# Spread rows over three passes, modulation products in the norm gap, norms scaled by two tiles in a two-layer encoder kernel

**Profile.** How to read it: one execution, slowest core, us unless ns; L and a number is a source line. 1 busy time by engine, 2 the same in 40 slices (tenths; PEclk the granted TensorE clock), 3 DMA queues, 4 the chain that set the end, 5 groups by cost and what they waited for, 6 DMA issues and landing times.

```text
span 1473.3 us, 25439 instructions
## 1 busy us (share of the span) xinstructions
PE 1339.8 (91%) x9740; PEld 745.9 (51%) x9741; DVE 415.5 (28%) x787; ACT 303.3 (21%) x522; POOL 88.6 (6%) x117
## 2 busy tenths in 40 slices
PE   5979889999999997978997998998899899899896
PEld 4766779999988586422332332332233233233235
DVE  4986346555323416151110111011011011011012
ACT  5452243334221313200110111101010011001101
POOL 0141000000000001200000000000000000000000
PEclk9999999999999997998999999999999999999998
DMA  9444982442468007699899999999999999999940
GB/s 398 196 173 193 384 351 101 192 183 94 182 273 340 3 19 325 282 399 424 325 428 428 409 431 427 429 411 428 428 411 427 431 408 430 429 410 431 429 172 30
DMA packets 33117, 466.39 MB, mean 317 GB/s; under 512 B 3680, under 2 KB 3808, under 8 KB 4256
## 3 DMA queue, kind: packets, MB, share of 16 engines
q1 hardware_dynamic: 32832, 464.56, 76.0%
q0 software_dynamic: 224, 0.94, 0.2%
HBM read 464.44 MB, written 1.05 MB: 316 GB/s over the span
## 4 chain that ended last, share of the span: by engine, by line
PE 71%; DMA 15%; DVE 4%; issue 2%; ACT 1%; DVEq 0%; SPq 0%; POOL 0%; ACTq 0%; POOLq 0%
PE psum L1841 24%; DMA ring<-in_moe 15%; PE psum L1906 11%; PE psum L1584 9%; PE psum L1601 4%; PE psum L1552 3%; PE psum L1353 2%; PE psum L1855 2%; PE psum L1660 2%; PE psum L1634 1%; PE psum L1899 1%; PE psum L1973 1%; PE psum L1816 1%; PE psum L1920 1%; PE psum L1477 1%
## 5 line engine op out<-in xcount | busy, mean ns | idle before, releaser
L1841 PE MATMUL psum<-ring 128*64 128x512 f32 x2016 | 453.4, 601 | 26.0 <-DMA ring<-in_moe 23.3
L1841 PEld LDWEIGHTS psum<-ring 128*64 128x64 f32 x2016 | 140.7, 138 | 310.2 <-issue 310.1
L1288 DVE TENSOR_TENSOR arena<-arena,psum 128x256 f32<-128x256 f32 x77 | 32.4, 421 | 503.6 <-ACT arena L809 501.0
L809 ACT ACTIVATE arena<-psum 128x256 f32<-128x256 f32 x77 | 29.5, 383 | 542.7 <-PE psum L1841 462.1
L1294 DVE TENSOR_TENSOR arena<-arena,psum 128x512 f32 x77 | 53.0, 688 | 240.5 <-PE psum L1906 212.7
L1584 PE MATMUL psum<-sq_r,arena_r 128*128 128x256 f32 x352 | 100.6, 286 | 7.0 <-DVE h_r L1094 5.5
L1584 PE MATMUL psum<-h_r,arena_r 128*128 128x256 f32 x352 | 100.0, 284 | 0.0
L1584 PE MATMUL psum<-sq_r,ring_r 128*128 128x256 f32 x352 | 99.8, 283 | 0.0
L1906 PE MATMUL psum<-ring,spread 128*64 128x512 f32 x336 | 81.3, 628 | 15.1 <-DMA ring<-in_moe 15.0
L1079 DVE TENSOR_TENSOR ring_r<-ring,arena_r 128x1024 fp32r<-128x1024 f32 x66 | 77.1, 1221 | 55.4 <-ACT arena_r L712 55.3
L501 POOL COPY ring<-arena 128x512 f32 x77 | 46.5, 619 | 755.2 <-PE psum L1841 663.6
(11 more groups left out here) (316 smaller groups left out, 1418.9 us busy)
## 6 DMA issues: line engine op xcount, KB each, us to landing
ring<-in_moe SPq DMA_DIRECT2D x168, 2048.0 KB, 12.5
ring<-in_pre SPq DMA_DIRECT2D x48, 2048.0 KB, 11.8
ring<-in_pre SPq DMA_DIRECT2D x5, 1024.0 KB, 5.3
ring<-in_pre SPq DMA_DIRECT2D x1, 1536.0 KB, 12.1
arena<-in_pa SPq DMA_DIRECT2D x1, 1154.0 KB, 5.4
x<-in_x SPq DMA_DIRECT2D x1, 1024.0 KB, 7.4
out<-h SPq DMA_DIRECT2D x1, 1024.0 KB, 3.9
ring<-in_pre SPq DMA_DIRECT2D x1, 768.0 KB, 9.3
```

Source lines behind the costliest of these rows:

```text
L1288: eng.tensor_tensor(by_tile(act_e[:, s, :]), by_tile(act_e[:, s, :]), up_part(side, s, 1), ALU.mult)\
L1841: ins = eng.matmul(bank[UP_BANK[side][s]][64 * j:64 * j + 64, :], hg_now[:, side, s, 4 * h + k, :], w[:, k, j, :], start=h == 0 and k == 0 ...
```

**Starting point.**

| what | value |
|---|---|
| median of 3 | 1475.24 us (1473.98 to 1475.75) |
| the profiled execution, its own time | 1475.06 us |
| its span | 1473.3 us |
| PE busy (share of the span) | 1339.8 us (91%) |
| PEld busy | 745.9 us (51%) |
| DVE busy | 415.5 us (28%) |
| ACT busy | 303.3 us (21%) |
| POOL busy | 88.6 us (6%) |
| mean granted TensorE clock | 0.972 |
| bytes moved | 466.39 MB, mean 317 GB/s |

**Task.**

```python
mod = silu(c) @ ada_w[layer] + ada_b[layer]
sh_m, sc_m, g_m, sh_f, sc_f, g_f = jnp.split(mod, 6, axis=-1)
h = modulate(rmsnorm(x, norm_mix_g[layer]), sh_m, sc_m)   # h * (1 + scale) + shift
y = ab_mixer(h, ...) if layer % 2 == 0 else mla_mixer(h, ...)
x = x + g_m * y
h = modulate(rmsnorm(x, norm_ffn_g[layer]), sh_f, sc_f)
y = swiglu(h, ...) if layer % 2 == 0 else moe_swiglu(h, ...)   # top 2 of 8 experts, d_ff 3584
x = x + g_f * y
...
return rmsnorm(x, final_g)
```

**Change tried.** Four things change.

- Ring slots: modulation item 3 goes to slot 4 instead of slot 0, items 14 and 15 to slots 3 and 4. On TensorE item 3 is computed right after items 0 to 2 and ahead of the turned matrices; ScalarE copies its row before it widens part 1, and scales the first norm between the two halves of `take_w(0)`.
- Norm 1: items 12 and 13 are computed after the last sum of squares, together with 14 and 15, where before item 12 stood before the output projection and item 13 within it. Their columns are taken after the norm, and the first unit of the dense SwiGLU alternates its two products over the tiles.
- Every norm: multiply and scale by two tiles instead of four, with the semaphores counted to match, and a `Sqrt` on a spare column ahead of the squares.
- The expert stage: 12 of the 15 spread units are built in three passes, two units between the products and the additions and two after them, and the last three after the third pass.

```diff
-_SLOTS = [0, 1, 2, 0, 1, 2, 0, 2, 1, 1, 1, 0, 1, 3, 4, 2, 0, 1, 2, 5, 6, 1, 0, 2, 1] + ...
+_SLOTS = [0, 1, 2, 4, 1, 2, 0, 2, 1, 1, 1, 0, 1, 3, 4, 2, 0, 1, 2, 5, 6, 1, 0, 3, 4] + ...
...
-            return bank[a % 2 + (0 if a < 14 else 2 if a in (20, 21) else 6)]
+            return bank[a % 2 + (0 if a < 12 else 2 if a in (12, 13, 20, 21) else 6)]
...
# ScalarE
+            def norm_squares(n):
+                if n:
+                    eng.activation(spare[:, :], kp("eps"), ACT.Sqrt)
                 for k in range(0, KD, 2):
...
+            def norm_scale(n, c):
+                sh, k = (n // 2) * 48 + (n % 2) * 24, 2 * c
+                eng.wait_ge(xn_ready, KD // 2 * n + c + 1)
+                eng.activation(h[:, k, :], sq[:, k, :], ACT.Identity, bias=mod[:, sh + k:sh + k + 1],
+                               scale=gain[:, n, k:k + 1]).then_inc(h_act, 1)
...
             copy_row(2)
-            take_w(0)
+            copy_row(3)
+            take_w(0, 0, 2)
+            norm_apply(0)
+            take_w(0, 2, 4)
             widen(1)
-            copy_row(3)
-            norm_apply(0)
...
-            copy_row(12)
...
-                high_parts(0)
-                copy_row(13)
-                high_parts(1)
-            norm(1, upto == 1)
...
-            copy_row(14)
-            copy_row(15)
+            high_parts(0)
+            high_parts(1)
+            norm_squares(1)
+            norm_root(1)
+            copy_row(12)
+            eng.wait_ge(mod_ready, 2)
+            for c in range(KD // 2):
+                norm_scale(1, c)
+                if c:
+                    copy_row(12 + c)
+                eng.wait_ge(h_act, KD // 2 + c + 1)
+                eng.wait_ge(h_dve, KD // 2 + c + 1)
+                eng.activation(h_hi[:, 2 * c:2 * c + 2, :], h[:, 2 * c:2 * c + 2, :], ACT.Copy).then_inc(hhi_ready, 1)
...
# VectorE
+            def norm_mult(n, c):
+                k = slice(2 * c, 2 * c + 2)
+                eng.tensor_tensor(sq[:, k, :], x[:, k, :], rstd[:, :].unsqueeze(1).to_broadcast([P, 2, T]),
+                                  ALU.mult).then_inc(xn_ready, 1)
...
+            for c in range(KD // 2):
+                norm_mult(1, c)
+                if c:
+                    norm_low(c - 1)
+                norm_scale(1, c)
+            norm_low(KD // 2 - 1)
+            for a in range(12, 16):
+                take_columns(a)
...
                     all_subs(eng, n_a, lambda s: product(0, base_a, s))
                     all_subs(eng, n_b, lambda s: product(1, base_b, s))
+                    between(0)
...
                     all_subs(eng, n_b, lambda s: add(1, base_b, start_b, s))
+                    between(1)
...
-                FIRST, EACH = 2, (UNITS - 1) // 2
+                FIRST, EACH = 3, 4
                 with eng.Fori(0, FIRST) as b:
-                    pair(b)
-                    for r in range(EACH):
-                        u = b * -EACH + (UNITS - 1 - r)
-                        spread_of(u, b * EACH + (r + 1), spread[:, bass.ds(u - 1, 1), :].rearrange("p a b -> p (a b)"))
+                    def some(part):
+                        for r in range(EACH // 2 * part, EACH // 2 * (part + 1)):
+                            u = b * -EACH + (UNITS - 1 - r)
+                            spread_of(u, b * EACH + (r + 1), spread[:, bass.ds(u - 1, 1), :].rearrange("p a b -> p (a b)"))
+
+                    pair(b, some)
+                for u in range(UNITS - FIRST * EACH - 1, 0, -1):
+                    spread_of(u, UNITS - u, spread[:, u - 1, :])
...
# TensorE
-            for a in range(3):
+            for a in range(4):
                 ada(a)
                 ada_turn(a)
...
             turn_w(0)
-            ada(3)
-            ada_turn(3)
             wide_tile("b", 0, uvb_ready)
...
             ada_turn(11)
-            ada(12)
             eng.wait_ge(glu_ready, 2)
             eng.sem_inc(slot_used[SLOT["glu"]], 1)
-            ada_turn(12)
...
             project_item(("out", 0), ab, OUT_BANKS[0:2], 4, lambda pair: None)
-            ada(13)
             project_item(("out", 1), ab, OUT_BANKS[2:4], 8, lambda pair: norm_sum(1, 4 * pair, 4 * pair + (2 if pair else 4)))
-            ada_turn(13)
             norm_sum(1, 6)
+            ada(12)
+            ada(13)
+            ada_turn(12)
             ada(14)
+            ada_turn(13)
             ada(15)
```

More of the change, by code:

```diff
@@ L49 @@
              ("ada", 20), ("ada", 21), ("wo", 0), ("wo", 1), ("ada", 22), ("ada", 23)])
-_SLOTS = [0, 1, 2, 0, 1, 2, 0, 2, 1, 1, 1, 0, 1, 3, 4, 2, 0, 1, 2, 5, 6, 1, 0, 2, 1] + [(5, 6, 0, 3, 4, 2, 1)[j % 7] for j in range(3, 33)]
+_SLOTS = [0, 1, 2, 4, 1, 2, 0, 2, 1, 1, 1, 0, 1, 3, 4, 2, 0, 1, 2, 5, 6, 1, 0, 3, 4] + [(5, 6, 0, 3, 4, 2, 1)[j % 7] for j in range(3, 33)]
 I_MOE = len(_NAMES)
@@ L118, in trunk @@
         arena = sb("arena", [P, ARENA])
+        spare = sb("spare_column", [P, 1])
         ring_r = [rounded("ring", [P, ITEM], i * ITEM) for i in range(SLOTS)]
@@ L198, in trunk @@
         s_tmp = ka("ct_re").rearrange("p (a b) -> p a b", a=2)
-        spare = ring[:, 3:7, :].rearrange("p a b -> p (a b)")
-        w_mat = spare[:, 0:8192].rearrange("p (t c n) -> p t c n", t=S5_TILES, c=2)
-        w_wide = [spare[:, 8192 + 4096 * c:8192 + 4096 * (c + 1)].rearrange("p (t n) -> p t n", t=S5_TILES) for c in range(2)]
+        wide_ring = ring[:, 3:7, :].rearrange("p a b -> p (a b)")
+        w_mat = wide_ring[:, 0:8192].rearrange("p (t c n) -> p t c n", t=S5_TILES, c=2)
+        w_wide = [wide_ring[:, 8192 + 4096 * c:8192 + 4096 * (c + 1)].rearrange("p (t n) -> p t n", t=S5_TILES) for c in range(2)]
         c_mat = [w_wide[c].rearrange("p t (a h) -> p t a h", a=4) for c in range(2)]
@@ L423, in _ @@
                     eng.wait_ge(slot_used[slot], TURN[name] - 1)
-                elif slot in (3, 4):
+                if name in (("out", 0), ("out", 1)):
                     eng.wait_ge(vw_ready, QUADS)
-                elif slot in (5, 6):
+                elif slot in (5, 6) and TURN[name] == 1:
                     eng.wait_ge(c_done, QUADS)
@@ L437, in _ @@
                     eng.dma_start(ring[:, m, :], moe_in[bass.ds(b, 1), m].rearrange("a p n -> p (a n)")).then_inc(item_in[m], 16)
-            eng.wait_ge(h_dve, 2 * (N_NORM + 1))
+            eng.wait_ge(h_dve, KD // 2 * (N_NORM + 1))
             eng.dma_start(out, h[:, :, :]).then_inc(stored, 16)
@@ L547, in copy_row @@
                 eng.activation(row[:, a % 2, :], ada_bank(a)[:, 0:P], ACT.Copy).then_inc(row_copied, 1)
-            def norm(n, final=False):
+            def norm_squares(n):
+                if n:
+                    eng.activation(spare[:, :], kp("eps"), ACT.Sqrt)
                 for k in range(0, KD, 2):
@@ L555, in norm @@
                     eng.activation(sq_of(n)[:, k:k + 2, :], x[:, k:k + 2, :], ACT.Square).then_inc(sq_ready, 1)
+            def norm(n, final=False):
+                norm_squares(n)
                 if n == 0:
@@ L568, in norm_apply @@
                 eng.wait_ge(mod_ready, n + 1)
[L569 to L576, removed]
+                for c in range(KD // 2):
+                    norm_scale(n, c)
+            def norm_scale(n, c):
[3 more added lines that the diff above has]
+                               scale=gain[:, n, k:k + 1]).then_inc(h_act, 1)
             eng.wait_ge(keep_s, 16)
@@ L610, in widen, with take_w @@
                 ins.then_inc(wide_ready, 1)
-            def take_w(q):
-                for i in range(4):
+            def take_w(q, start=0, end=4):
+                for i in range(start, end):
                     g = 4 * q + i
@@ L712, in high_parts @@
                     eng.activation(hi_piece(f, n), w, ACT.Copy).then_inc(whi_ready, 1)
-            copy_row(12)
-            if upto >= 2:
-                eng.wait_ge(ab_ready, 2)
-                high_parts(0)
-                copy_row(13)
-                high_parts(1)
-            norm(1, upto == 1)
[L721 to L725, removed]
-            copy_row(14)
-            copy_row(15)
+            eng.wait_ge(ab_ready, 2)
+            high_parts(0)
+            high_parts(1)
+            norm_squares(1)
+            norm_root(1)
+            copy_row(12)
+            eng.wait_ge(mod_ready, 2)
[6 more added lines that the diff above has]
+                eng.activation(h_hi[:, 2 * c:2 * c + 2, :], h[:, 2 * c:2 * c + 2, :], ACT.Copy).then_inc(hhi_ready, 1)
             if upto >= 2:
@@ L839, in norm_apply, with norm_scale @@
                 eng.wait_ge(rstd_ready, n + 1)
[L840 to L852, removed]
+                for c in range(KD // 2):
+                    norm_mult(n, c)
+                    norm_scale(n, c, final)
+            def norm_mult(n, c):
+                k = slice(2 * c, 2 * c + 2)
+                eng.tensor_tensor(sq[:, k, :], x[:, k, :], rstd[:, :].unsqueeze(1).to_broadcast([P, 2, T]),
+                                  ALU.mult).then_inc(xn_ready, 1)
```

(60 more changed lines are left out.)

**Outcome.** The edit saved 0.98% of the run time.

| | before | after |
|---|---|---|
| median of 4 | 1474.7 us (1473.98 to 1475.75) | 1460.47 us (1458.89 to 1461.39) |
| ratio | | 0.9902, 95% interval 0.9885 to 0.9919 |
| span of the profiled execution | 1473.3 us | 1457.1 us |
| PE busy | 1339.8 us | 1337.9 us |
| DVE busy | 415.5 us | 415.2 us |

What follows compares the result with a forecast made beforehand. TensorE and small work it awaits set the pace to about 590 us, then the weight stream at about 428 GB/s. 4 + 6 + 5 + 8 = 23 us, less 2 for losses, gave 1454 us, range 1446 to 1464.

Steps and rivals of the forecast that it cites:

- the idle transfers in two slices: Expert stage: spread rows, at most five in a row, recover 8 us; slices at 399 and 325 GB/s cost 2.5 and 8.9.
- Norms 2, 3 and final: At these three norms: 1.28 us of table load each and about 0.5 us for finer pieces, 5 us in all.
- Fourth modulation item: Early end: item before the wide tiles, row copied ahead of a widening; h and TensorE shifts bring the scan forward about 4 us.
- Norm ahead of the SwiGLU (norm 1): Before the FFN: about 3.7 us from before the gap, 1.2 from the gap, perhaps 1 from the clock; 6 us.
- The slow side of the forecast: Spreads hold down banks, three passes lose 3 us twice; early items gain nothing, products overrun: 1480 us; chance of slower 0.01.

**Why the direction and the range held, and what the sum missed.**

The main cause of the gain, its largest single part, is the spread rows (the matrices that VectorE builds early in the expert stage). Before, VectorE built seven units of about 1.5 us each in a row after the first expert pass and eight after the second (the forecast counted seven), and TensorE waited 11.9 us in two stops, of 3.9 and 8.0 us, for the products behind them. It fell behind the weight stream, slots were released late, and the transfers, the limit of that stage, idled. Spread over three passes, this wait for VectorE is gone. Three kernels with the old loop took 861.1 to 862.8 us from the first expert matmul to the last sum of squares, five with the new one 853.0 to 855.4 us: means of 862.2 and 854.1, 8.1 us. With only this loop put into the kernel before, the time fell by 8.5 us to 1465.78 us; with only this loop put back in the changed kernel it rose by 5.5 us to 1465.97 us. That is between 5.5 and 8.5 of the 14.2 us. The other changes together, with the old loop, gave 8.3 us by the time (5.9 to 10.8 by its interval) and 6.6 us by the stages. The forecast counted the idle transfers in two slices of the profile's page (2.5 and 8.9 us) and took 8 us. That step held.

Why idle transfers and not the 11.9 us: the ring has seven slots, so the stream can run ahead and part of a stop of TensorE is absorbed, and the low clock behind a stop is added to it (behind the two stops 16 expert matmuls took 5.92 and 6.45 us instead of 3.65). Two rows, one for each kernel, of the 30 us that hold the first stop. Columns: stretch, its length, then PE, PEld, DVE, ACT and POOL busy (instructions), granted clock, DMA share, GB/s. The kernel before:

```profile
625.00:655.00 30.00, 25.73 (x154) 8.88 (x154) 13.06 (x29) 2.82 (x5) 1.41 (x2) 0.89 0.97 392
```

The kernel after:

```profile
618.00:648.00 30.00, 29.27 (x184) 10.19 (x182) 9.36 (x21) 3.58 (x7) 1.84 (x3) 1.00 1.01 425
```

VectorE has less to do in this stretch and TensorE has more done; the transfers run at 425 instead of 392 GB/s. Behind the second stop the transfers fall short somewhat later: in the stretches from 60 to 90 and 90 to 120 us behind the start of these (685 to 745 us before, 678 to 738 us after) they run at 374 and 354 GB/s before, at 424 and 405 after.

The forecast summed four terms to 23 us and took 2 off, 21 us (1454 us); 14.2 us came, and the time lies 3.5 us inside the range's slow end of 1464 us. The range held because it was wide: one term of 5 us had its mechanism wrong, and a second was twice too large.

- Norms 2, 3 and final, forecast 5 us: wrong, and the largest miss. The step that failed is the wait: it took the 1.28 us table load ahead of the root for part of the chain. The load ran while TensorE summed the last square, and only 0.1 us of it stuck out; without the early load the changed kernel took 1460.99 us instead of 1460.47. The finer pieces of the final norm lengthened the end by 0.4 us (15.1 to 15.5 us behind the last sum), as VectorE alone does all its tiles and has more instructions. Ahead of norms 2 and 3 TensorE's wait for h fell from 1.4 to 0.3 us and from 4.9 to 3.8 us, but behind norm 3 most of it did not stay: the matmuls that had waited took 7.47 us instead of 7.09, the modulation products behind them 4.46 instead of 4.07, and at the end of TensorE's next wait for VectorE, 5.0 us long in both kernels, 0.3 us were left. From the first SwiGLU matmul to the first expert matmul the kernels without the new norm code took 378.0 and 376.6 us, the five with it 374.4 to 375.2 (mean 374.8), a gain of 2.5 us; 2.0 to 2.75 us is the clock's share at the first 48 matmuls told below, which leaves the finer pieces 0.5 us or less. Against the kernel before with its hole filled, which has that clock without the new norm code (375.9 us), they are left with 1.1 us. Neither is clear of the scatter: 378.0 and 376.6 us come from the same work.
- Fourth modulation item, forecast 4 us: too large. The item came 2.7 us earlier (32.73 instead of 35.42 us) and the scan began 2.05 us earlier (80.11 instead of 82.16 us). The scan waits for a copy on POOL that starts when TensorE has turned the last widened matrix, and that start moved by only 1.5 us (75.09 instead of 76.63 us), so VectorE's wait for POOL grew from 3.97 to 4.5 us; the other 0.5 us are the copies themselves (3.77 instead of 4.28 us). At the first GLU matmul the mean is 1.7 us (164.6 us in the three kernels with the old order, 162.8 in the five with the new). Single kernels differ there by over 3 us, so the 1.7 us are uncertain; the 2.05 us at the scan are from one trace each. The step that failed is adding the shifts of h and of TensorE: only the later one of the two counts.
- Norm ahead of the SwiGLU (norm 1), forecast 6 us: about 5 us came, in other parts, the clock's share counted where it arises. From the first GLU matmul to the first SwiGLU matmul 2.8 us (53.6 to 50.8 us); of the 3.7 us of modulation products moved into the hole 1.6 us went into a new wait of the output projection for VectorE, which item 12 had covered. The hole itself gave 0.5 us (from the end of the last square to the first matmul 10.3 us before, 9.8 us after) instead of 1.2: here too the table load had run beside the sum of squares (it ended 0.1 us behind it), and the four products now end the gap. The clock gave more than the 1 us forecast. Before:

```profile
217.30:223.00 5.70, 5.64 (x26) 5.67 (x27) 1.05 (x1) 4.04 (x4) 0.00 (x0) 0.50 0.90 382
```

and after:

```profile
213.80:225.00 11.20, 11.20 (x100) 11.20 (x97) 6.25 (x14) 8.26 (x10) 0.00 (x0) 1.00 0.97 410
```

  The granted clock behind the hole was 0.50, the lower of its two levels (1.2 of 2.4 GHz), for 5.7 us, and is 1.00 now that TensorE is busy ahead of it. The first 48 matmuls take 5.83 us instead of 8.58. In the kernel before with the hole filled by repeated products they took 6.6 us, so the filling does it, not the move; that kernel's time, 1473.74 us, is 0.5 us lower, with an interval from 1.9 us faster to 1.0 us slower, so how much of the 2 us reached the end is not shown. The Trainium skill, page "TensorE: Matmul & The Clock Gate", section "Part 1: The HAM clock gate", says that the default state is throttled and activity releases the throttle; the trace agrees: the clock stood at 0.50 behind the hole and came back while the matmuls ran.

What the measured stages add up to: 1.7 to the GLU, 2.8 to the SwiGLU, 2.5 to the experts, 8.1 in the expert stage, less 0.4 at the end: 14.7 us, against 14.2 us measured.

The slow side of the forecast was that spread units built between products and additions would hold back TensorE's result banks. It did not come: with two units there or none the expert stage took 853.4 and 853.0 us.

What moving modulation items 12 and 13 into the hole is worth by itself is not shown. With the two back ahead of it the kernel took 1461.43 us, 1.0 us more and inside the scatter, and the way from the first GLU to the first SwiGLU matmul was 54.1 instead of 50.9 us. But in that kernel item 15 waited 4.45 us for its weights, whose slot is freed only when the output projection ends, and this wait alone is longer than the 3.2 us. How much the finer norm could gain with weights already there stays open.

**What to carry to other kernels.**

Side work on an engine that feeds a streaming stage should be cut so that no run of it lasts longer than the work that the waiting engine has in hand at that point: 15 units in runs of seven and eight behind the first two passes cost about 8 us, in runs of two to five over three passes next to nothing, with the same busy time. Where the run stands matters as well: with all units of a pass behind its additions, four behind the second pass made TensorE wait 2.1 us, and seven behind the third none. Before a table load or a wait is counted as gain, look at what the other engines do in the same microseconds: it counts only if it ends last. Gains ahead of a join don't add, only the later arrival moves it.

**What the runs showed of the hardware that was not expected.**

A hole of 5.47 us in TensorE's work was followed by 5.7 us at a granted clock of 0.50, and narrow modulation products (128 x 32 weights, 128 columns) in that hole were enough to have 1.00 behind it, in the changed kernel and in the one with repeated products. Where such products came only behind a wait of 4.45 us, they themselves ran at 0.57 (3.29 us instead of 1.95), and the matmuls behind them at 1.00. A table load of 1.28 us on ScalarE was followed by its activation within 0.02 us, with no further pause.
